# Down projections of two of the three hidden chunks as seven block products each pair of outputs

## The chip, the cores and the metric

One core of one Trainium2 chip runs the whole program. The metric is device time in microseconds (us). TensorE (PE) does the matrix products into PSUM; VectorE (DVE), ScalarE (ACT) and GpSimd (POOL) prepare operands and combine results; SyncE (SP) issues the loads. Each engine works through its own instructions in order and waits on semaphores that the others raise.

## What is computed

Two batches of 256 tokens (512 together) pass through two layers. Each layer has two SwiGLU blocks, called f = 0 and f = 1 here, with retention and differential attention between them. In float32:

```python
def _swiglu(x, wg, wu, wd):
    return (jax.nn.silu(x @ wg) * (x @ wu)) @ wd
...
h = x + 0.5 * _swiglu(_rmsnorm(x, ffn1_norm[l]), ffn1_wg[l], ffn1_wu[l], ffn1_wd[l])
```

The model width is 1024 (8 tiles of 128), the hidden width 2816 (22 tiles of 128).

## The kernel before

Activations lie transposed, with tokens along the free axis. Every float32 operand is split into a high part (an ACT copy to fp32r) and a low part (the difference to it), and one product is three matmuls: high by high, low weights and low activations by the other's high (`three`, L691 to L693).

The 22 hidden tiles of a SwiGLU go in chunks of 8, 8 and 6 (`CHUNKS`). For each chunk the kernel first makes the gated tiles and then adds their down projection to `h`. The first two tiles of a SwiGLU ("classic") are plain products over 512 tokens. Each of the other 20 is a "fast" tile: its gate and up products together are a 2 by 2 block product (gate or up by first or second half of the weights' rows, against two batches of tokens), done as seven block products of 256 tokens, Winograd's form of Strassen's scheme, in the order p1, p6, p2, p5, p7, p4, p3. That needs sums of weight blocks (T1 to T4), each of which has to be split into high and low again. For one fast tile POOL does five instructions: `lo_gate` (L594, low part of the gate weights), `differences` (L604, L606: T1 and T3), `lo_differences` (L613, their low parts) and `lo_b22` (L621). `lo_differences` needs the high parts from ACT (`hi_differences`, L1119), and that comes on ACT right after `copy_t1` (L1137), which waits for the differences:

```python
if i + 1 < n:
    copy_t1(l, f, c, i + 1)
    hi_differences(l, f, c, i + 1)
    hi_t2(l, f, c, i + 1)
    hi_b22(l, f, c, i + 1)
    if i + 2 < n:
        hi_gate(l, f, c, i + 2)
```

T2 and T4 go through DVE: `sum_t2`, ACT's `hi_t2`, and `lo_t` (L1607), for which p6 waits; then `sum_t4` (L1601), `hi_t4` (L1149) and `lo_t` again, for which p4 waits. DVE also adds the seven products up (`sum_c11` L1614 to `sum_c12` L1644), scales by the norm factor (`fast_gate`, L1650), and multiplies gate and up after ACT's silu (`fast_mult`, L1657; L1659 scales up's side); `hi_gated` (ACT, L1164) and `lo_gated` (DVE, L1588) split the result. Each engine's order of work is written out by hand; POOL is two tiles ahead of PE in it.

The down projection of a chunk is plain: for each of 8 outputs `down_part` takes 8 (or 6) weight tiles by 512 tokens, three matmuls each; DVE adds the output to `h` (`add_output`, L1542). POOL splits one 1024-wide unit for it (`lo`, L585, in two halves), and near the end of that stage it begins on the first tiles of the next chunk. During the down projection of chunk 1 of f = 0, DVE and ACT also compute the layer's small functions (`layer_functions`: decay tables and lambda, L1767 to L1831).

## Time and profile before

| what | before |
|---|---|
| median of 3 runs | 1902.07 us (1901.91 to 1903.26) |
| the profiled execution | 1902.16 us, of which the span of the trace is 1900.3 us |
| PE busy | 1882.2 us, 11550 matmuls, granted clock 0.998 |
| POOL, DVE, ACT busy | 1207.8, 1137.4, 906.3 us |
| a stage of eight fast tiles, and of a down projection of 8 tiles | 79.9 us, 44.5 us |

Busy time is a sum over instructions. A chain of waits can bound a stage in which no engine but PE is busy all the time, so the stages and the waits in them say more than the shares.

### The profile page before, as it was taken

The page shows a single profiled execution, that of the slowest core. Times are in us where ns is not written, and L with a number is a line of the kernel's source. Part 1 is how long each engine was busy: PE and PEld are TensorE (multiplying, and loading weights), DVE is VectorE, ACT ScalarE, POOL GpSimd, SP SyncE. Part 2 cuts the span into 40 slices and gives each one's busy share as a digit, 9 for nine tenths or more (in the row PEclk, how much of TensorE's full clock was granted, in tenths as well). Part 3 has the DMA queues.
Part 4 walks back from the last instruction along what each step waited for, and adds up shares of the span by engine and source line. Part 5 has one row for each costly group of instructions (what it writes and reads, how often), then busy time and mean ns, then how long its engine had stood idle before and what let it go on. Part 6 is the DMA issues. An engine that isn't in the chain of part 4 may idle for free.

```text
span 1900.3 us, 29706 instructions
## 1 busy us (share of the span) xinstructions
PE 1882.2 (99%) x11550; PEld 1677.2 (88%) x11550; DVE 1137.4 (60%) x1857; ACT 906.3 (48%) x1449; POOL 1207.8 (64%) x814
## 2 busy tenths in 40 slices
PE   9999999999999999999999999999999999999997
PEld 7989989888888989989889898998788889899896
...
GB/s 157 137 100 124 133 84 112 78 100 67 67 67 111 89 112 89 105 97 105 84 101 158 74 104 113 88 89 111 78 68 77 45 111 112 111 90 134 68 109 69
DMA packets 54999, 186.46 MB, mean 98 GB/s; under 512 B 6440, under 2 KB 7976, under 8 KB 54860
## 3 DMA queue, kind: packets, MB, share of 16 engines
...
q14 instruction: 47, 0.39, 0.1%
...
## 4 chain that ended last, share of the span: by engine, by line
PE 88%; POOL 6%; DVE 2%; ACT 2%; issue 1%; DMA 0%; SPq 0%; DVEq 0%; ACTq 0%; POOLq 0%
PE bank L691 17%; PE bank L693 17%; PE bank L692 17%; PE pair L691 9%; PE pair L693 9%; PE pair L692 9%; POOL w_lo L594 1%; PE pair L986 1%; POOL w_lo_x L613 1%; POOL w_lo L613 1%; PE pair L1014 1%; PE bank L971 1%; PE bank L1026 1%; PE bank L729 1%; PE bank L738 1%
## 5 line engine op out<-in xcount | busy, mean ns | idle before, releaser
L585 POOL TENSOR_TENSOR w_lo<-raw,w_hi 128x512 fp32r<-128x512 f32 (+1 forms) x240 | 315.6, 1340 | 384.9 <-ACT w_hi L1093 384.8
L691 PE MATMUL bank<-hg_hi,w_hi 128*128 128x256 f32 (+1 forms) x1396 | 447.0, 320 | 0.7 <-DVE bank L1575 0.7
L692 PE MATMUL bank<-hg_lo,w_hi 128*128 128x256 f32 (+1 forms) x1396 | 441.3, 316 | 0.0
L693 PE MATMUL bank<-hg_hi,w_lo 128*128 128x256 f32 (+1 forms) x1396 | 441.2, 316 | 0.0
L691 PEld LDWEIGHTS bank<-hg_hi,w_hi 128*128 128x128 f32 x1396 | 264.8, 190 | 22.0 <-issue 5.0
L692 PEld LDWEIGHTS bank<-hg_lo,w_hi 128*128 128x128 f32 x1396 | 265.0, 190 | 18.2 <-issue 1.2
L693 PEld LDWEIGHTS bank<-hg_hi,w_lo 128*128 128x128 f32 x1396 | 265.0, 190 | 17.6
L1093 ACT ACTIVATE w_hi<-raw 128x1024 fp32r<-128x1024 f32 (+1 forms) x120 | 124.2, 1035 | 264.3 <-PE bank L693 126.9
L1542 DVE SCALAR_TENSOR_TENSOR h<-pair,h 128x512 f32<-128x512 f32 x100 | 68.9, 690 | 259.4 <-PE pair L693 259.2
L691 PE MATMUL pair<-a_hi,w_hi 128*128 128x512 f32 x440 | 172.7, 393 | 1.9 <-issue 1.1
L693 PE MATMUL pair<-a_hi,w_lo 128*128 128x512 f32 x440 | 171.7, 390 | 0.0
L692 PE MATMUL pair<-a_lo,w_hi 128*128 128x512 f32 x440 | 171.3, 389 | 0.0
L613 POOL TENSOR_TENSOR w_lo_x<-raw,w_hi_x 128x1024 fp32r<-128x1024 f32 x40 | 96.6, 2415 | 86.4 <-ACT w_hi_x L1119 86.4
L691 PE MATMUL bank<-mix_hi,w_hi_x 128*128 128x256 f32 x480 | 135.9, 283 | 1.9 <-DVE u L1620 1.0
L613 POOL TENSOR_TENSOR w_lo<-raw_x,w_hi 128x1024 fp32r<-128x1024 f32 x40 | 96.5, 2413 | 63.1 <-ACT w_hi L1119 63.1
L691 PE MATMUL bank<-mix_hi,w_hi 128*128 128x256 f32 x480 | 135.3, 282 | 0.5 <-DVE w_lo L1607 0.5
L1160 ACT ACTIVATE bank<-bank 128x512 f32<-128x512 f32 x88 | 51.1, 581 | 176.9 <-DVE bank L1650 176.9
L693 PE MATMUL bank<-mix_hi,w_lo_x 128*128 128x256 f32 x480 | 135.3, 282 | 0.0
L692 PE MATMUL bank<-mix_lo,w_hi 128*128 128x256 f32 x480 | 135.1, 281 | 0.0
L692 PE MATMUL bank<-mix_lo,w_hi_x 128*128 128x256 f32 x480 | 134.9, 281 | 0.0
L693 PE MATMUL bank<-mix_hi,w_lo 128*128 128x256 f32 x480 | 134.5, 280 | 0.0
L594 POOL TENSOR_TENSOR w_lo<-raw_x,w_hi 128x1024 fp32r<-128x1024 f32 x40 | 96.5, 2414 | 17.8 <-ACT w_hi L1110 17.8
...
## 6 DMA issues: line engine op xcount, KB each, us to landing
...
```

The lines of the kernel that those rows point to most:

```text
L585: ins = pool.tensor_tensor(columns(lo_[:, part, :]), source[:, part.start * P:part.stop * P], columns(hi[:, part, :]).bitcast(F32), ALU.su ...
L594: pool.tensor_tensor(columns(lo_), raw_tiles(RAW_AT["t", m, 0], UT), columns(hi).bitcast(F32), ALU.subtract).then_inc(g_lo, 1)
L613: pool.tensor_tensor(columns(lo_).rearrange("p (a b) -> p a b", a=2), both, columns(hi).rearrange("p (a b) -> p a b", a=2).bitcast(F32), A ...
L691: pe.matmul(out, hi[:, 0, :], m_hi, start=first, stop=False)
L692: pe.matmul(out, hi[:, 0, :], m_lo, start=False, stop=False)
L693: return pe.matmul(out, lo_[:, 0, :], m_hi, start=False, stop=last)
L729: pe.matmul(outs[s], w_hi[:, s, k, :], hg_hi[:, k, :], start=k == 0, stop=False)
L738: pe.matmul(outs[s], w_hi[:, s, k, :], hg_lo[:, k, :], start=False, stop=False)
L971: last = pe.matmul(o_diff[:, b * SEQ:(b + 1) * SEQ], v[:, b * QT + kt, hd_n, :], a_t[:, kt, :], start=kt == 0, stop=kt == QT - 1)
L1093: act.activation(columns(hi), raw_tiles(RAW_AT["e", e], TILES_OF[e]), ACT.Copy).then_inc(hi_done, 1)
L1160: act.activation(gated, gated, ACT.Silu).then_inc(silu_done, 1)
L1542: dve.scalar_tensor_tensor(out=h[:, k, :], in0=product, scalar=half, in1=h[:, k, :], op0=ALU.mult, op1=ALU.add).then_inc(h_ready, 1)
```

## The change

The down projections of chunks 0 and 1 (`PAIRED = 2`) become block products too. Two outputs of 128 rows make a block ("d"), with the eight hidden tiles as even and odd halves: seven products of 256 tokens over four tiles, as for a fast tile ("t"). A SwiGLU is now one row of 28 blocks (`BLOCKS`): 6 t, 4 d, 8 t, 4 d, 6 t, handled by one loop on each engine. The last chunk's down projection stays plain.

- The loads bring the raw weights of a d block as they do for a t block, two units of 512 KB; ACT and POOL do the same weight sums and splits for it.
- The sums of the other operand, the gated tiles, are made on chip for each pair of an even and an odd tile: `copy_even` (ACT), `token_difference` and `gated_mixtures` (DVE), and their splits `hi_s14`, `hi_s2` (ACT), `lo_s14`, `lo_s2` (DVE).
- Up's side of the gated tiles of chunks 0 and 1 is no longer scaled by the norm factor; `pair_outputs` scales the outputs instead, with two instructions for the pair, and adds them to `h` with two more.
- The first d block of a chunk has an order of its own on PE (`opening_pair`), with three of four tiles of four products first.
- `layer_functions` moves from the down projection of chunk 1 into steps 2, 4, 5 and 8 of the attention stage, its exponentials on ACT to steps 3 and 6. The scaling of `h` by the last layer's norm (`scale_h`) moves to `former_output` in blocks 2 to 9.

```diff
...
+BLOCKS = []
+for _c in range(len(CHUNKS)):
+    BLOCKS += [("t", _c, _i) for _i in range(0 if _c else CLASSIC, CHUNKS[_c])]
+    if _c < PAIRED:
+        BLOCKS += [("d", _c, _q) for _q in range(KD // 2)]
+NB = len(BLOCKS)
...
-            def chunk_opening(l, f, c):
-                i = tiles_in(c)[0]
-                lo_gate(l, f, c, i)
-                differences(l, f, c, i)
-                if c == 0:
-                    lo_gate(l, f, c, i + 1)
-                lo_differences(l, f, c, i)
-                if c == 0:
-                    differences(l, f, c, i + 1)
-                lo_b22(l, f, c, i)
-                if c:
-                    lo_gate(l, f, c, i + 1)
-                    differences(l, f, c, i + 1)
             def ffn(l, f):
                 for e in range(E_DOWN):
                     lo(l, E_FFN[f] + e)
-                for c, n in enumerate(CHUNKS):
-                    chunk_opening(l, f, c)
-                    for i in tiles_in(c):
-                        if i + 1 < n:
-                            lo_differences(l, f, c, i + 1)
-                            lo_b22(l, f, c, i + 1)
-                        if i + 2 < n:
-                            lo_gate(l, f, c, i + 2)
-                            differences(l, f, c, i + 2)
-                        elif i + 2 == n:
-                            lo(l, down_unit(f, c, 0))
-                    for k in range(1, KD):
-                        lo(l, down_unit(f, c, k))
+                lo_gate(l, f, 0)
+                differences(l, f, 0)
+                lo_gate(l, f, 1)
+                lo_differences(l, f, 0)
+                differences(l, f, 1)
+                lo_b22(l, f, 0)
+                for b in range(NB):
+                    if b + 1 < NB:
+                        lo_differences(l, f, b + 1)
+                        lo_b22(l, f, b + 1)
+                    if b + 2 < NB:
+                        lo_gate(l, f, b + 2)
+                        differences(l, f, b + 2)
+                    elif b + 2 == NB:
+                        lo(l, down_unit(f, 0))
+                for k in range(1, KD):
+                    lo(l, down_unit(f, k))
...
+            def opening_pair(l, f, b):
+                m = index(f, b)
+                c = BLOCKS[b][1]
+                g, t13, x = FAST_SLOTS[b % 2]
+                early, late = range(KH - 1), range(KH - 1, KH)
+                def part(q, w, half, ks):
+                    fast_product(q, w, half, *operand("d", q), ks, first_p6 if q == 6 else None)
+                pe.wait_ge(g_lo, at(g_lo, l, m + 1))
+                pe.wait_ge(p1_copied, at(p1_copied, l, m))
+                pe.wait_ge(a_ready, at(a_ready, l, tile_of(f, c, UT - 2) + 1))
+                part(1, g, 0, range(KH))
+                pe.wait_ge(t13_lo, at(t13_lo, l, m + 1))
+                pe.wait_ge(c22_done, at(c22_done, l, m))
+                part(7, t13, 1, range(KH))
+                pe.wait_ge(u2_done, at(u2_done, l, m))
+                part(2, g, 1, early)
+                pe.wait_ge(s14_lo, at(s14_lo, l, mixture_index(f, c, JS - 2) + 1))
+                part(5, t13, 0, early)
+                pe.wait_ge(b22_lo, at(b22_lo, l, m + 1))
+                pe.wait_ge(c12_done, at(c12_done, l, m))
+                part(3, x, 1, early)
+                pe.wait_ge(x_lo, at(x_lo, l, 2 * m + 1))
+                pe.wait_ge(s2_lo, at(s2_lo, l, mixture_index(f, c, JS - 2) + 1))
+                part(6, x, 0, early)
+                pe.wait_ge(a_ready, at(a_ready, l, tile_of(f, c, UT - 1) + 1))
+                part(2, g, 1, late)
+                pe.wait_ge(s14_lo, at(s14_lo, l, mixture_index(f, c, JS - 1) + 1))
+                part(5, t13, 0, late)
+                part(3, x, 1, late)
+                pe.wait_ge(s2_lo, at(s2_lo, l, mixture_index(f, c, JS - 1) + 1))
+                part(6, x, 0, late)
+                pe.wait_ge(x_lo, at(x_lo, l, 2 * m + 2))
+                part(4, t4_slot(b), 0, range(KH))
...
+            def block_slot(l, f, b):
+                kind, c, i = BLOCKS[b - 1] if b else ("", 0, 0)
+                m = index(f, b)
+                paired = kind == "t" and c < PAIRED
+                if b == 0:
                     return
-                if i + 1 < n:
-                    copy_t1(l, f, c, i + 1)
-                    hi_differences(l, f, c, i + 1)
-                    hi_t2(l, f, c, i + 1)
-                    hi_b22(l, f, c, i + 1)
-                    if i + 2 < n:
-                        hi_gate(l, f, c, i + 2)
+                if kind == "t":
+                    silu(l, f, c, i)
+                copy_p1(l, f, b)
+                if paired and i % 2 == 0:
+                    copy_even(l, f, c, i)
+                if not first_pair(b):
+                    hi_t4(l, f, b)
+                if kind == "t":
+                    hi_gated(l, f, c, i)
+                if first_pair(b):
+                    hi_t4(l, f, b)
+                if paired and i % 2:
+                    hi_s14(l, f, c, i // 2)
+                    hi_s2(l, f, c, i // 2)
+                if l + f == 0 and b in BIAS_BLOCKS:
+                    bias_step(BIAS_BLOCKS.index(b))
+                if b + 1 < NB:
+                    copy_t1(l, f, b + 1)
+                    hi_differences(l, f, b + 1)
+                    hi_t2(l, f, b + 1)
+                    hi_b22(l, f, b + 1)
+                    if b + 2 < NB:
+                        hi_gate(l, f, b + 2)
...
+            def token_difference(l, f, c, i):
+                dve.wait_ge(even_copied, at(even_copied, l, mixture_index(f, c, i // 2) + 1))
+                dve.tensor_tensor(gated[:, SEQ:T], gated[:, 0:SEQ], even[:, SEQ:T], ALU.subtract).then_inc(s3_done, 1)
+            def gated_mixtures(l, f, c, i):
+                j = mixture_index(f, c, i // 2)
+                dve.wait_ge(act_ready, at(act_ready, l, tile_of(f, c, i) + 1))
+                if j:
+                    dve.wait_ge(s14_lo, at(s14_lo, l, j))
+                dve.tensor_tensor(s14[:, 0:SEQ], gated[:, SEQ:T], even[:, SEQ:T], ALU.add).then_inc(s1_done, 1)
+                dve.wait_ge(s1_done, at(s1_done, l, j + 1))
+                dve.tensor_tensor(even[:, 0:SEQ], even[:, 0:SEQ], s14[:, 0:SEQ], ALU.subtract).then_inc(s2_done, 1)
+                dve.wait_ge(s2_done, at(s2_done, l, j + 1))
+                dve.tensor_tensor(s14[:, SEQ:T], gated[:, 0:SEQ], even[:, 0:SEQ], ALU.add).then_inc(s4_done, 1)
+            def lo_s14(l, f, c, j):
+                dve.wait_ge(s14_hi, at(s14_hi, l, mixture_index(f, c, j) + 1))
+                dve.tensor_tensor(s14_l[:, j, :], s14, s14_h[:, j, :].bitcast(F32), ALU.subtract).then_inc(s14_lo, 1)
+            def lo_s2(l, f, c, j):
+                dve.wait_ge(s2_hi, at(s2_hi, l, mixture_index(f, c, j) + 1))
+                dve.tensor_tensor(s2_l[:, j, :], even[:, 0:SEQ], s2_h[:, j, :].bitcast(F32), ALU.subtract)\
+                    .then_inc(s2_lo, 1)
+            def pair_outputs(l, f, b):
+                m = index(f, b)
+                _, c, q = BLOCKS[b]
+                dve.wait_ge(c11_done, at(c11_done, l, m + 1))
+                dve.wait_ge(c21_done, at(c21_done, l, m + 1))
+                dve.wait_ge(c22_done, at(c22_done, l, m + 1))
+                dve.wait_ge(c12_done, at(c12_done, l, m + 1))
+                for out in (gated, odd_out):
+                    dve.scalar_tensor_tensor(out=out, in0=out, scalar=0.5, in1=norm(f), op0=ALU.mult, op1=ALU.mult)\
+                        .then_inc(out_scaled, 1)
+                for k, out in ((2 * q, gated), (2 * q + 1, odd_out)):
+                    dve.wait_ge(out_scaled, at(out_scaled, l, (f * PAIRED + c) * KD + k + 1))
+                    if l and f + c == 0:
+                        dve.wait_ge(scaled, at(scaled, l - 1, k + 1))
+                    dve.tensor_tensor(h[:, k, :], out, h[:, k, :], ALU.add).then_inc(h_ready, 1)
...
+            def block_slot(l, f, b):
+                kind, c, i = BLOCKS[b - 1] if b else ("", 0, 0)
+                paired = kind == "t" and c < PAIRED
+                following = 0 < b < NB - 1
+                opens = first_pair(b)
+                if kind == "t":
+                    fast_gate(l, f, b - 1)
+                    if paired and i % 2 == 0 and i > (0 if c else 2):
+                        lo_s14(l, f, c, i // 2 - 1)
+                        lo_s2(l, f, c, i // 2 - 1)
+                    fast_mult(l, f, b - 1)
+                elif kind == "d":
+                    pair_outputs(l, f, b - 1)
+                if paired and i % 2:
+                    gated_mixtures(l, f, c, i)
+                if b and not opens:
+                    lo_t(l, f, b, 1)
+                if paired and i % 2 == 0:
+                    token_difference(l, f, c, i)
+                if kind == "t":
+                    lo_gated(l, f, c, i)
+                if opens:
+                    lo_s14(l, f, c, i // 2)
+                    lo_s2(l, f, c, i // 2)
+                    lo_t(l, f, b, 1)
+                    sum_t2(l, f, b + 1)
+                    lo_t(l, f, b + 1, 0)
+                    sum_t4(l, f, b + 1)
+                    former_output(l, f, b)
+                sum_c11(l, f, b)
+                sum_u2(l, f, b)
+                if following and not opens:
+                    sum_t2(l, f, b + 1)
+                if b == 0:
+                    lo_s14(l, f, 0, 0)
+                    lo_s2(l, f, 0, 0)
+                sum_u43(l, f, b)
+                sum_c22(l, f, b)
+                if following and not opens:
+                    lo_t(l, f, b + 1, 0)
+                    sum_t4(l, f, b + 1)
+                if not opens:
+                    former_output(l, f, b)
+                sum_c21(l, f, b)
+                sum_c12(l, f, b)
...
```

On POOL, this is what stands after the last fast tile of chunk 0. Before, the units of the down projection follow (`w_lo<-raw_x,w_hi 128x512`, two instructions each), and then the first tile of chunk 1:

```order
L613 TENSOR_TENSOR w_lo_x<-raw,w_hi_x 128x1024
L621 TENSOR_TENSOR w_lo_x<-raw,w_hi_x 128x512
L585 TENSOR_TENSOR w_lo<-raw_x,w_hi 128x512 x4
L585 TENSOR_TENSOR w_lo<-raw,w_hi 128x512 x4
L585 TENSOR_TENSOR w_lo_x<-raw_x,w_hi_x 128x512 x4
L585 TENSOR_TENSOR w_lo<-raw,w_hi 128x512 x2
L585 TENSOR_TENSOR w_lo_x<-raw,w_hi_x 128x512 x2
L594 TENSOR_TENSOR w_lo<-raw_x,w_hi 128x1024
L604 TENSOR_TENSOR raw_x<-raw_x 128x512
L606 TENSOR_TENSOR raw_x<-raw_x 128x512
```

Now the five instructions of a block follow, the same for d and t, and so on for all 28 blocks:

```order
L657 TENSOR_TENSOR w_lo_x<-raw,w_hi_x 128x1024
L664 TENSOR_TENSOR w_lo_x<-raw,w_hi_x 128x512
L639 TENSOR_TENSOR w_lo<-raw_x,w_hi 128x1024
L649 TENSOR_TENSOR raw_x<-raw_x 128x512
L651 TENSOR_TENSOR raw_x<-raw_x 128x512
L657 TENSOR_TENSOR w_lo<-raw_x,w_hi 128x1024
L664 TENSOR_TENSOR w_lo<-raw_x,w_hi 128x512
```

The sixteen short instructions between two chunks are gone, and the group of five repeats without a break; its lines moved from L594, L604, L606, L613, L621 to L639, L649, L651, L657, L664.

On DVE, this is the row of work after the sums of one fast tile, from `sum_c12` to the next `sum_c11`. Before:

```order
L1644 TENSOR_TENSOR up<-bank,u 128x256
L1650 TENSOR_TENSOR bank<-bank,acc 128x512 [waits c21_done,c11_done]
L1657 TENSOR_TENSOR bank<-bank,up 128x512 [waits c12_done,c22_done,silu_done]
L1659 TENSOR_TENSOR bank<-bank,acc 128x512 [waits unscaled]
L1607 TENSOR_TENSOR w_lo<-bank,w_hi 128x512 [waits x_hi]
L1588 TENSOR_TENSOR a_lo<-bank,a_hi 128x512 [waits a_hi_done]
L1614 TENSOR_TENSOR bank<-bank,p_copy 128x256 [waits a_ready,p1_copied,p2_done]
```

Now, after an even tile (`s_l` are the low parts of the sums, `a_t` holds the copy of the even tile):

```order
L1765 TENSOR_TENSOR up<-bank,u 128x256
L1771 TENSOR_TENSOR bank<-bank,acc 128x512 [waits c21_done,c11_done]
L1805 TENSOR_TENSOR s_l<-pair,s_h 128x512 [waits s14_hi]
L1809 TENSOR_TENSOR s_l<-a_t,s_h 128x256 [waits s2_hi]
L1780 TENSOR_TENSOR bank<-bank,up 128x512 [waits c12_done,c22_done,silu_done]
L1714 TENSOR_TENSOR w_lo_x<-bank,w_hi_x 128x512 [waits x_hi]
L1789 TENSOR_TENSOR bank<-bank,a_t 128x256 [waits even_copied]
L1698 TENSOR_TENSOR a_lo<-bank,a_hi 128x512 [waits a_hi_done]
L1732 TENSOR_TENSOR bank<-bank,p_copy 128x256 [waits a_ready,p1_copied,p2_done]
```

The two low parts stand ahead of the multiplication, and the token difference stands ahead of `lo_gated`; the second scaling is gone.

## Rows read from the trace of the kernel before

**Rows 1.** The page: span, busy time by engine, the chain that ended last.

```profile
span 1900.3 us, 29706 instructions
...
PE 1882.2 (99%) x11550; PEld 1677.2 (88%) x11550; DVE 1137.4 (60%) x1857; ACT 906.3 (48%) x1449; POOL 1207.8 (64%) x814
...
PE 88%; POOL 6%; DVE 2%; ACT 2%; issue 1%; DMA 0%; SPq 0%; DVEq 0%; ACTq 0%; POOLq 0%
```

**Rows 2.** Busy time by stage (PE, PEld, DVE, ACT, POOL), layer 0, f = 0.

```profile
34.50:97.10 62.60, 61.01 (x505) 60.28 (x506) 49.12 (x90) 36.13 (x59) 49.80 (x31) 1.00 0.38 130
97.10:141.60 44.50, 44.35 (x195) 35.95 (x194) 10.28 (x16) 10.11 (x13) 25.70 (x18) 1.00 0.28 89
141.60:221.50 79.90, 79.90 (x674) 79.90 (x673) 57.82 (x104) 42.66 (x68) 63.95 (x39) 1.00 0.35 123
221.50:266.00 44.50, 44.35 (x195) 35.94 (x194) 23.71 (x51) 15.45 (x21) 25.55 (x18) 1.00 0.32 102
266.00:325.90 59.90, 59.90 (x505) 59.90 (x504) 42.41 (x76) 31.10 (x50) 47.44 (x31) 1.00 0.32 110
```

**Rows 3.** POOL in order of time, one fast tile of chunk 1.

```profile
164.49 1.30 POOL L604 TENSOR_TENSOR raw<-raw 128x512 f32<-128x512 f32 x1
165.86 1.30 POOL L606 TENSOR_TENSOR raw<-raw 128x512 f32<-128x512 f32 x1
168.85 2.41 POOL L613 TENSOR_TENSOR w_lo_x<-raw,w_hi_x 128x1024 fp32r<-128x1024 f32 x1 [1.69 <-ACT w_hi_x L1119]
171.23 1.29 POOL L621 TENSOR_TENSOR w_lo_x<-raw,w_hi_x 128x512 fp32r<-128x512 f32 x1
172.48 2.41 POOL L594 TENSOR_TENSOR w_lo<-raw_x,w_hi 128x1024 fp32r<-128x1024 f32 x1
175.03 1.30 POOL L604 TENSOR_TENSOR raw_x<-raw_x 128x512 f32<-128x512 f32 x1
```

**Rows 4.** ACT in order of time, in that tile.

```profile
167.19 0.60 ACT L1137 ACTIVATE bank<-raw 128x512 f32<-128x512 f32 x1 [1.37 <-POOL raw L606]
167.73 1.04 ACT L1119 ACTIVATE w_hi_x<-raw 128x1024 fp32r<-128x1024 f32 x1
```

**Rows 5.** PE in order of time, start of p6, last two tiles of chunk 0.

```profile
77.91 0.39 PE L691 MATMUL bank<-mix_hi,w_hi 128*128 128x256 f32 x1 [0.23 <-DVE w_lo L1607]
...
88.44 0.39 PE L691 MATMUL bank<-mix_hi,w_hi_x 128*128 128x256 f32 x1 [0.26 <-DVE w_lo_x L1607]
```

**Rows 6.** POOL in order of time, L613 of blocks 2 and 5, chunk 0.

```profile
55.46 2.41 POOL L613 TENSOR_TENSOR w_lo<-raw_x,w_hi 128x1024 fp32r<-128x1024 f32 x1 [1.70 <-ACT w_hi L1119]
...
87.06 2.41 POOL L613 TENSOR_TENSOR w_lo_x<-raw,w_hi_x 128x1024 fp32r<-128x1024 f32 x1 [1.69 <-ACT w_hi_x L1119]
```

**Rows 7.** DVE in order of time, after that last L613.

```profile
87.70 0.68 DVE L1607 TENSOR_TENSOR w_lo_x<-bank,w_hi_x 128x512 fp32r<-128x512 f32 x1
...
89.69 0.69 DVE L1650 TENSOR_TENSOR bank<-bank,acc 128x512 f32<-128x512 f32 x1
91.03 0.70 DVE L1657 TENSOR_TENSOR bank<-bank,up 128x512 f32<-128x512 f32 x1 [0.65 <-ACT bank L1160]
```

**Rows 8.** DVE instructions on SBUF operands alone beside POOL's, in order of time.

```profile
253.68 2.24 DVE L1831 SCALAR_TENSOR_TENSOR lam<-lam,pr 128x1 f32<-128x1 f32 x1
...
253.38 2.53 POOL L594 TENSOR_TENSOR w_lo<-raw_x,w_hi 128x1024 fp32r<-128x1024 f32 x1
...
373.96 3.34 DVE L1852 TENSOR_TENSOR cs<-cs,rms 128x512 f32<-128x512 f32 x2
```

**Rows 9.** ACT in order of time, block 2's opening in chunk 0.

```profile
51.97 0.60 ACT L1164 ACTIVATE a_hi<-bank 128x512 fp32r<-128x512 f32 x1 [0.72 <-DVE bank L1659]
53.80 0.60 ACT L1137 ACTIVATE bank<-raw_x 128x512 f32<-128x512 f32 x1 [1.23 <-POOL raw_x L606]
```

**Rows 10.** DVE in order of time, attention, step 3.

```profile
382.30 0.69 DVE L1944 TENSOR_TENSOR rg<-bank,rms 128x512 f32<-128x512 f32 x1 [4.27 <-PE bank L693]
```

More of the change, by code:

```diff
@@ L363, in build @@
-        unscaled = signal("unscaled", 2 * FAST)
+        p_done = {q: signal(f"p{q}_done", 2 * NB) for q in range(1, 8)}
+        g_hi = signal("g_hi", 2 * NB)
+        g_lo = signal("g_lo", 2 * NB)
+        t1_done = signal("t1_done", 2 * NB)
+        t13_done = signal("t13_done", 2 * NB)
+        t13_hi = signal("t13_hi", 2 * NB)
+        t13_lo = signal("t13_lo", 2 * NB)
+        b22_hi = signal("b22_hi", 2 * NB)
+        b22_lo = signal("b22_lo", 2 * NB)
+        t1_copied = signal("t1_copied", 2 * NB)
@@ L840, in classic_tiles, with fast_product @@
                     product(gate_up[1][s - 2], CLASSIC_SLOT[s], hg_hi, hg_lo, KD).then_inc(gu_done, 1)
-            def fast_product(q, w, half, m_hi, m_lo):
-                for k in range(KH):
-                    last = three(prod[q], (w, KH * half + k), m_hi[:, k, :], m_lo[:, k, :], k == 0, k == KH - 1)
-                last.then_inc(p_done[q], 1)
+            def fast_product(q, w, half, m_hi, m_lo, ks=range(KH), out=None):
+                for k in ks:
+                    last = three(prod[q] if out is None else out, (w, KH * half + k), m_hi[:, k, :], m_lo[:, k, :], k == 0, k == KH - 1)
+                if ks[-1] == KH - 1:
+                    last.then_inc(p_done[q], 1)
             def blocks_of(rows, half):
@@ L1130, in copy_t1, with hi_b22 @@
+            def hi_b22(l, f, b):
+                raw_wait(l, ("t", index(f, b), 1))
+                slot_free(l, f, b, 2, 3)
+                hi, _ = w_tiles(FAST_SLOTS[b % 2][2], KH, KH)
+                act.activation(columns(hi), raw_block(b, 1, 1), ACT.Copy).then_inc(b22_hi, 1)
+            def copy_t1(l, f, b):
+                m = index(f, b)
                 act.wait_ge(t13_done, at(t13_done, l, m + 1))
@@ L1156, in copy_p1, with copy_even, hi_s14, hi_s2 @@
                 act.activation(p1_copy[:, :], prod[1], ACT.Copy).then_inc(p1_copied, 1)
+            def copy_even(l, f, c, i):
+                j = mixture_index(f, c, i // 2)
+                act.wait_ge(act_ready, at(act_ready, l, tile_of(f, c, i) + 1))
+                if j:
+                    act.wait_ge(s2_lo, at(s2_lo, l, j))
+                act.activation(even, gated, ACT.Copy).then_inc(even_copied, 1)
+            def hi_s14(l, f, c, j):
+                act.wait_ge(s4_done, at(s4_done, l, mixture_index(f, c, j) + 1))
+                act.activation(s14_h[:, j, :], s14, ACT.Copy).then_inc(s14_hi, 1)
+            def hi_s2(l, f, c, j):
+                act.wait_ge(s2_done, at(s2_done, l, mixture_index(f, c, j) + 1))
+                act.activation(s2_h[:, j, :], even[:, 0:SEQ], ACT.Copy).then_inc(s2_hi, 1)
             def silu(l, f, c, i):
@@ new lines, in ffn @@
+                for b in range(NB):
+                    block_slot(l, f, b)
+                c, n = len(CHUNKS) - 1, CHUNKS[-1]
+                fast_gate(l, f, NB - 1)
+                fast_mult(l, f, NB - 1)
+                lo_gated(l, f, c, n - 1)
+                if f == 0:
+                    dve.wait_ge(par_in, at(par_in, l, 16 * 6))
+                for k in range(KD):
+                    add_output(l, down_output(f, k), k, down[k % 2], 0.5)
+                    if f == 0:
+                        lo_part(l, 1, k, par_at("mix_g", k))
+                        add_square(l, 0, k)
+                    else:
+                        if k < KD - 1:
+                            add_square(l, 2, k)
+                        if l == DEPTH - 1:
+                            continue
+                        lo_part(l, 3, k, next_gain[:, k:k + 1])
+                        add_next_square(l, KD, k, next_sq)
@@ L2001 @@
         for c, n in enumerate(CHUNKS):
-            w_dn[:, f, c, :, :, 0:n] = down[:, :, :, j:j + n]
+            ks = [*range(0, n, 2), *range(1, n, 2)] if c < PAIRED else [*range(n)]
+            w_dn[:, f, c, :, :, 0:n] = down[:, :, :, [j + k for k in ks]]
             j += n
```

667 lines of the change are left out of this document (328 added, 339 removed).

## The prediction

> **What bounds the kernel now.** I read the page first, then the busy time by stage, then the engines in order of time. The page [rows 1] shows a span of 1900.3 us; the chain that ended last runs through PE for 88% and POOL for 6%, while POOL is busy for only 1207.8 us. The stages [rows 2] show what PE needs. A down projection of 8 hidden tiles takes 44.50 us for 192 matmuls of 512 columns. Eight fast tiles take 79.90 us for 672 of 256 columns, 9.99 us a tile, and PE never idles there. The first chunk's six fast tiles take 62.60 us, where the last chunk's six take 59.90.
>
> The reader should ask why, and look at POOL in order of time [rows 3]. One tile costs POOL L613 2.41, L621 1.29, L594 2.41, L604 and L606 1.30 each: 8.7 us, under PE's 9.99. But L604 starts at 164.49 and the next one at 175.03: a round lasts **10.54 us**. The rest is a wait of 1.69 us on ACT, for L1119. ACT in turn [rows 4] waits for POOL's L606, and then runs L1137 and L1119 before POOL's L613 may start. So POOL and ACT form a closed loop, whose length does not depend on PE, and which is 0.55 us slower per tile than PE. In chunk 1 this costs nothing, as POOL comes into the chunk ahead and loses 0.55 us of its lead per tile. In chunk 0 there is no lead: PE waits at p6 of the last two tiles [rows 5], 77.91 and 88.44, 10.53 us apart, each time for DVE's L1607, the last link behind this loop. L613 of blocks 2 and 5 [rows 6] stand 31.60 us apart, three rounds of 10.53.
>
> **What the change removes.** Per SwiGLU two stages of 44.50 us go and eight blocks of 84 narrow matmuls come. At 9.99 us that is 39.95 instead of 44.50 us for each of the eight stages, a gain of 4.55 x 8 = 36.4 us, if PE remained the bound. [...]
>
> **What it takes away with them.** The down projection was where POOL got ahead: it was busy for 25.70 of those 44.50 us [rows 2]. Now a d block gives POOL and ACT the work of a fast tile, in the same order, so the loop goes round 28 times without a break. Nothing in it became shorter. L613 of block 2 starts at 55.46; from L613 of block 5 (87.06) to the end of the stage (97.10) PE needed 10.04 us while paced by the loop, and block 27 ends the same way. Block 27's L613 comes no earlier than 55.46 + 25 x 10.54 = 318.96, the stage ends no earlier than 329.0, where it ended at 325.90 before: **+3.1 us** per SwiGLU, 12.4 in all (the other three stand alike).
>
> **What it adds to the loop.** I put t = 0 at L613 of a round. Then [rows 3, 6, 7] POOL has L594 from 3.6 to 6.0, L606 ends at 8.84, and ACT's L1137 starts at 8.87. Before, ACT had nothing left to do by then. DVE scales the gate at 2.63, multiplies at 3.97 [rows 7].
>
> *Even tiles.* Between these, lo_s14 (0.7, from 3.3) and lo_s2 now stand. lo_s2 asks at 3.9 and is the only new instruction with both inputs in SBUF. What such an instruction meets is seen elsewhere [rows 8]: a scalar_tensor_tensor of one element took 2.24 us and ended with POOL's L594; two cs products on SBUF alone took 1.67 us each, where one with a PSUM input takes 0.7. So lo_s2 should be held to the end of POOL's L594 at 6.0 and end at 6.3. Behind it queue the multiplication (to 7.0), ACT's copy_even (7.6) and hi_t4 (8.1), DVE's L1607 (8.8) and token difference (9.2), ACT's hi_gated (9.75). Only then can ACT run copy_t1, at 9.65 instead of 8.87: +0.78 us to the round. Five even tiles per SwiGLU have lo_s2 in this place: **+3.9**. The Trainium skill, SBUF — State Buffer, section Who interferes with whom, has a DVE instruction with two SBUF inputs block against a GpSimd one that reads SBUF, for the whole instruction. By that rule the sum is the same; if no such blocking held on 256 elements, the even rounds would stay at 10.54 and the first rival's sum would stand.
>
> *Odd tiles* add three dependent sums of 0.45, hi_s14 and hi_s2 behind hi_gated, and end near 8.2: hidden in the wait before 8.87. *d blocks* add four DVE instructions of 0.7 (2.7 to 5.3) and drop the gated tile's work: hidden.
>
> *First d block of a chunk.* It follows an odd tile whose DVE runs 0.76 late from the even round: mixtures end at 6.8, hi_gated 7.4, hi_t4, hi_s14, hi_s2 at 8.7; then DVE's lo_s14 to 9.2, lo_s2 to 9.5, L1607 to 10.1. copy_t1 waits for that: 10.13 instead of 8.87, +1.26, twice: **+2.5**. PE, with its split order, ends this block at about 11.7 and recovers within three blocks.
>
> *Opening.* copy_even and a token difference enter the chain of tile 0 (+0.6 at block 1's L613); then tile 1's mixtures, lo_s14 and lo_s2 of the first pair and tile 2's copy and difference stand ahead of hi_gated, which started at 51.97 [rows 9] and should end at 56.0. ACT's L1137 had 1.23 us of waiting for POOL before it [rows 9]; it comes at 55.94 instead of 53.80: **+2.1**. That takes it that lo_s2 asks (49.05) just before POOL takes up L594; if after, it waits 2.1 us more.
>
> *Moved functions.* They are 13.4 us of DVE (23.71 less 10.28, [rows 2]), now in steps of attention in which DVE idles 4.27 us before a projection arrives [rows 10]. A step's share is up to 5 us; two banks lie between it and PE. I take 0; at most 2 us per layer. scale_h delays one first d block by 0.6.
>
> **Sum.** 4 x (3.1 + 3.9 + 2.5 + 2.1) + 0.6 = 47 us on the profiled 1902.16 us (which is the median, 1902.07, within 0.1): **1949 us**.
>
> **Rivals.**
> 1. *The loop binds, DVE's additions don't:* lo_s2 isn't held. Then even rounds cost nothing and the first d block follows a punctual DVE (+0.5). 4 x (3.1 + 1.0 + 2.1) = 25: 1927 us; if even the opening hides, 1914. For it: no 256-element case in the rows. Against: the one-element case was held.
> 2. *PE stays the bound (faster):* if the loop went round in 9.99 or less, all 36 us come: 1866 us. It would need 0.55 us off POOL's or ACT's part of it, from instructions that didn't change. Against: the rounds of 10.54 in chunk 1 [rows 3] and of 10.53 in chunk 0 [rows 6], where PE already waits for the loop.
> 3. *More is held:* the opening's lo_s2 falls behind POOL's L594 (4 x 2.1) or attention's functions delay a projection (2 x 2): 1958 to 1965 us.
>
> **How the numbers follow.** Forecast (1940 to 1956) 0.50; rival 1 (1913 to 1939) 0.28; rival 3 (1957 to 1968) 0.12; rival 2 0.07; nothing to be seen 0.02. The range must leave out no more than 0.2: rival 2, the lowest end of rival 1 and the upper part of rival 3 fall out, which makes it 1918 to 1961. A change under 0.2% (3.8 us) can't be told from none here. Faster 0.07, same 0.02, slower 0.91.
>
> **What would show it.** POOL's second line of a block (L649 after) should come every 10.54 us through t and d blocks alike, 11.3 after even tiles, 11.8 at the first d block, and never faster. PE should idle about 0.5 us per block, before p6, released by DVE's L1714, and more before p4 after even tiles. L1809 should last about 2.4 us in even rounds. Blocks of 9.99 us, or no idle on PE, would make the prediction wrong at its root; L1809 at 0.4 us would make it too high by some 22 us.

## The result, and the profile after

The changed kernel took **1955.14 us** (median; 1954.95 to 1956.98) against 1902.59 us for the kernel before: a ratio of 1.028, 95% interval 1.0268 to 1.0292, 52.6 us slower. The forecast was 1949 us, in a range of 1918 to 1961. The profiled execution, 1956.98 us, is 1.8 us above the other three. Its stretch ahead of the first fast tile is 0.8 us longer than before.

The page of the changed kernel, its span and the busy time by engine, as in [rows 1]:

```profile
span 1955.2 us, 33344 instructions
...
PE 1874.3 (96%) x12702; PEld 1714.3 (88%) x12702; DVE 1410.2 (72%) x2381; ACT 1019.3 (52%) x1701; POOL 1320.4 (68%) x846
```

PE is busy for 7.9 us less than before, and the span is 54.9 us longer. PE's share fell from 99% to 96%, and the next engine, DVE, is at 72%, so the time went into waits. (A part of them counts as busy: chunk 1's tiles below show 82.22 us of PE, where the same products took 79.90 before.) Busy time by stage (from to, length, then PE, PEld, DVE, ACT, POOL), layer 0, f = 0, which answers to [rows 2]:

```profile
35.33:102.52 67.19, 61.99 (x504) 60.42 (x505) 56.95 (x103) 39.61 (x67) 49.79 (x30) 1.00 0.34 113
102.52:145.39 42.87, 40.95 (x339) 40.17 (x337) 31.92 (x62) 19.70 (x32) 33.97 (x20) 1.00 0.31 104
145.39:232.65 87.26, 82.22 (x675) 80.38 (x673) 70.32 (x125) 47.84 (x81) 69.25 (x41) 1.00 0.31 107
232.65:275.49 42.84, 40.95 (x339) 40.17 (x337) 31.89 (x62) 19.74 (x32) 33.94 (x20) 1.00 0.34 117
275.49:338.47 62.98, 61.54 (x507) 60.31 (x505) 46.36 (x85) 32.82 (x54) 51.81 (x33) 1.00 0.31 100
```

The d stages did get shorter, 42.87 and 42.84 us for 44.50. The stages of fast tiles, which do the same products as before, lost more: 62.60 to 67.19, 79.90 to 87.26, 59.90 to 62.98. The same view over whole pieces, first the four SwiGLUs from their first fast tile to the end of chunk 2's tiles, then the two stretches between (plain down projection, attention, classic tiles):

```profile
35.33:338.47 303.14, 287.64 (x2353) 281.44 (x2353) 237.44 (x432) 159.72 (x264) 238.76 (x142) 1.00 0.32 108
640.07:941.33 301.26, 286.99 (x2354) 281.17 (x2353) 234.39 (x425) 158.02 (x262) 237.53 (x142) 1.00 0.30 98
1000.26:1306.32 306.06, 287.29 (x2354) 281.26 (x2352) 242.54 (x436) 158.29 (x263) 242.38 (x142) 1.00 0.30 100
1607.88:1908.82 300.94, 286.96 (x2354) 281.16 (x2352) 234.37 (x425) 158.01 (x262) 236.17 (x141) 1.00 0.29 98
338.47:640.07 301.60, 300.44 (x1382) 245.56 (x1381) 191.39 (x268) 152.72 (x264) 151.09 (x112) 1.00 0.25 81
1306.32:1607.88 301.56, 300.40 (x1383) 245.56 (x1382) 190.78 (x268) 152.76 (x264) 153.12 (x113) 1.00 0.25 81
```

Before, these took 291.39, 289.20, 290.06, 289.14, 300.52 and 300.52 us. So the SwiGLUs lost 11.75, 12.06, 16.00 and 11.80 us and the stretches between 1.08 and 1.04: 53.7 of the 54.9.

**The round.** POOL in order of time in chunk 1, an even round (in which DVE finishes an even tile) and an odd one (L657 was L613, L639 was L594, L651 was L606):

```profile
177.28 2.39 POOL L657 TENSOR_TENSOR w_lo_x<-raw,w_hi_x 128x1024 fp32r<-128x1024 f32 x1 [1.69 <-ACT w_hi_x L1211]
...
180.89 2.40 POOL L639 TENSOR_TENSOR w_lo<-raw_x,w_hi 128x1024 fp32r<-128x1024 f32 x1
...
184.79 1.27 POOL L651 TENSOR_TENSOR raw_x<-raw_x 128x512 f32<-128x512 f32 x1
188.55 2.40 POOL L657 TENSOR_TENSOR w_lo<-raw_x,w_hi 128x1024 fp32r<-128x1024 f32 x1 [2.48 <-ACT w_hi L1211]
...
199.07 2.42 POOL L657 TENSOR_TENSOR w_lo_x<-raw,w_hi_x 128x1024 fp32r<-128x1024 f32 x1 [1.70 <-ACT w_hi_x L1211]
```

From 188.55 to 199.07 is the old round, 10.52 us, with the old wait of 1.70 us for ACT. From 177.28 to 188.55 it is 11.27, with a wait of 2.48. What came between is seen on DVE and ACT. DVE in order of time, in the same even round:

```profile
181.10 2.47 DVE L1809 TENSOR_TENSOR s_l<-a_t,s_h 128x256 fp32r<-128x256 f32 x1
183.49 0.69 DVE L1780 TENSOR_TENSOR bank<-bank,up 128x512 f32<-128x512 f32 x1
```

ACT in order of time, there:

```profile
184.21 0.60 ACT L1254 ACTIVATE a_t<-bank 128x512 f32<-128x512 f32 x1 [2.71 <-DVE bank L1780]
...
186.40 0.60 ACT L1275 ACTIVATE a_hi<-bank 128x512 fp32r<-128x512 f32 x1 [1.10 <-DVE bank L1789]
186.89 0.60 ACT L1228 ACTIVATE bank<-raw_x 128x512 f32<-128x512 f32 x1
```

`lo_s2` (L1809) asked at 181.10, when POOL had just begun L639, and lasted 2.47 us, until POOL's instruction was over. The multiplication (L1780), `copy_even` (L1254) and `hi_gated` (L1275) followed it, and `copy_t1` (L1228) began at 186.89 without a wait of its own, though POOL's L651 was done at 186.06. PE waits for the low parts that DVE makes last (L1714): 0.26 us ahead of p6, whose wait comes from the old loop before this `lo_s2` had begun, and 1.45 ahead of p4, whose L1714 stands behind `lo_s2`, the multiplication and ACT's `hi_t4`:

```profile
178.66 0.38 PE L724 MATMUL bank<-mix_hi,w_hi_x 128*128 128x256 f32 x1 [0.26 <-DVE w_lo_x L1714]
186.08 0.38 PE L724 MATMUL bank<-hg_hi,w_hi_x 128*128 128x256 f32 x1 [1.45 <-DVE w_lo_x L1714]
```

L657 of blocks 2, 6, 7 and 27, POOL in order of time, layer 0, f = 0:

```profile
58.47 2.40 POOL L657 TENSOR_TENSOR w_lo<-raw_x,w_hi 128x1024 fp32r<-128x1024 f32 x1 [2.96 <-ACT w_hi L1211]
...
102.08 2.40 POOL L657 TENSOR_TENSOR w_lo<-raw_x,w_hi 128x1024 fp32r<-128x1024 f32 x1 [2.48 <-ACT w_hi L1211]
...
114.16 2.40 POOL L657 TENSOR_TENSOR w_lo_x<-raw,w_hi_x 128x1024 fp32r<-128x1024 f32 x1 [3.25 <-ACT w_hi_x L1211]
...
328.44 2.40 POOL L657 TENSOR_TENSOR w_lo_x<-raw,w_hi_x 128x1024 fp32r<-128x1024 f32 x1 [1.69 <-ACT w_hi_x L1211]
```

The first d block's round is 12.08 us. The 25 rounds from block 2 to block 27 take 269.97 us: 18 of 10.52, five of 11.28 and two of 12.08 make 269.9. The stage then ends 10.03 us after the last L657.

**Attention.** Of the 1.0 us, 0.94 is one wait, in the step that holds the decay tables. DVE in order of time:

```profile
413.18 1.46 DVE L2011 TENSOR_SCALAR decay<-o_r,lg 128x384 f32<-128x384 f32 x1
414.67 1.53 DVE L2014 SCALAR_TENSOR_TENSOR decay<-o_d,lg,decay 128x384 f32<-128x384 f32 x1
...
417.11 0.68 DVE L2140 TENSOR_TENSOR acc<-bank,rms 128x512 f32<-128x512 f32 x1
417.71 0.74 DVE L2086 SCALAR_TENSOR_TENSOR dkq<-dkq,lam,s 128x512 f32<-128x512 f32 x1
```

PE in order of time, there:

```profile
418.50 1.13 PE L1079 MATMUL pair<-dkq 64*128 64x256 f32 x8 [0.94 <-DVE dkq L2086]
```

The normed projection (L2140, L2086) stands behind eight instructions of decay tables; the scores wait 0.94 us for it.

**Layer 1's first SwiGLU** lost 4.2 us more than the others. `scale_h` (L1654), once in each of blocks 2 to 9, is work that they lack. DVE in order of time:

```profile
1046.99 1.24 DVE L1654 SCALAR_TENSOR_TENSOR h<-h,fin_gain,rms 128x512 f32<-128x512 f32 x1
```

POOL in order of time, beside it:

```profile
1046.39 1.30 POOL L664 TENSOR_TENSOR w_lo<-raw_x,w_hi 128x512 fp32r<-128x512 f32 x1
1047.65 2.85 POOL L639 TENSOR_TENSOR w_lo<-raw,w_hi 128x1024 fp32r<-128x1024 f32 x1
```

`scale_h` takes 1.24 us where the one that fell in POOL's idle time in a run below took 0.74, and POOL's L639, at 2.85 instead of 2.40, is held in its turn. Rounds there last 10.9 to 11.7 us, the first d block's 13.2. In the four rounds behind it the hold of POOL is the price: its L664 takes 1.71 to 1.76 us instead of 1.30, and those rounds 10.94 to 11.00 instead of 10.52.

### The profile page after: what moved, and what is told of

It is laid out like the page before. It is cut to its first block and busy times, and to the rows that moved or that the text cites. A ratio compares the mean times of both kernels' runs of the same rounds, so it can differ in the third digit from the quotient of the medians.

```text
span 1955.2 us, 33344 instructions
## 1 busy us (share of the span) xinstructions
PE 1874.3 (96%) x12702; PEld 1714.3 (88%) x12702; DVE 1410.2 (72%) x2381; ACT 1019.3 (52%) x1701; POOL 1320.4 (68%) x846
## 5 line engine op out<-in xcount | busy, mean ns | idle before, releaser
L630 POOL TENSOR_TENSOR w_lo<-raw,w_hi 128x512 fp32r<-128x512 f32 (+1 forms) x192 | 253.7, 1345 | 285.8 <-ACT w_hi L1186 285.8
L657 POOL TENSOR_TENSOR w_lo_x<-raw,w_hi_x 128x1024 fp32r<-128x1024 f32 x56 | 134.7, 2405 | 117.0 <-ACT w_hi_x L1211 117.0
L657 POOL TENSOR_TENSOR w_lo<-raw_x,w_hi 128x1024 fp32r<-128x1024 f32 x56 | 134.6, 2404 | 115.2 <-ACT w_hi L1211 115.2
L1186 ACT ACTIVATE w_hi<-raw 128x1024 fp32r<-128x1024 f32 (+1 forms) x96 | 98.8, 1029 | 148.2 <-PE bank L726 120.1
L639 POOL TENSOR_TENSOR w_lo<-raw_x,w_hi 128x1024 fp32r<-128x1024 f32 x56 | 135.6, 2422 | 17.4 <-ACT w_hi L1203 17.4
L724 PE MATMUL bank<-a_hi,w_hi 128*128 128x256 f32 (+1 forms) x448 | 135.7, 303 | 4.9 <-POOL w_lo L657 3.3
L639 POOL TENSOR_TENSOR w_lo<-raw,w_hi 128x1024 fp32r<-128x1024 f32 x56 | 135.8, 2425 | 1.0 <-ACT w_hi L1203 1.0
L725 PE MATMUL bank<-a_lo,w_hi 128*128 128x256 f32 (+1 forms) x448 | 133.4, 298 | 0.0
L726 PE MATMUL bank<-a_hi,w_lo 128*128 128x256 f32 (+1 forms) x448 | 133.3, 298 | 0.0
```

The costliest lines, as they stand in the source:

```text
L630: ins = pool.tensor_tensor(columns(lo_[:, part, :]), source[:, part.start * P:part.stop * P], columns(hi[:, part, :]).bitcast(F32), ALU.su ...
L639: pool.tensor_tensor(columns(lo_), raw_tiles(RAW_AT["t", m, 0], UT), columns(hi).bitcast(F32), ALU.subtract).then_inc(g_lo, 1)
L657: pool.tensor_tensor(columns(lo_).rearrange("p (a b) -> p a b", a=2), both, columns(hi).rearrange("p (a b) -> p a b", a=2).bitcast(F32), A ...
L724: pe.matmul(out, hi[:, 0, :], m_hi, start=first, stop=False)
L725: pe.matmul(out, hi[:, 0, :], m_lo, start=False, stop=False)
L726: return pe.matmul(out, lo_[:, 0, :], m_hi, start=False, stop=last)
```

## The experiments

The theory: POOL and ACT form a closed loop (POOL's differences, ACT's `copy_t1` and `hi_differences`, POOL's `lo_differences`), which now runs 28 rounds without a break, and `lo_s2` held by POOL makes some rounds longer. The rival: the 273 us of work that DVE gained set the round, and POOL's wait only follows.

**1. `hi_differences` ahead of `copy_t1`.**

```diff
-                    copy_t1(l, f, b + 1)
                     hi_differences(l, f, b + 1)
+                    copy_t1(l, f, b + 1)
```

> Theory (the loop POOL differences, ACT copy_t1, ACT hi_differences, POOL lo_differences sets the round): hi_differences, now ahead of copy_t1 on ACT, leaves out copy_t1's 0.60 us and its wait for DVE's lo_t. The round falls from 10.53 to 9.93, under PE's 9.99, so PE bounds: 26 rounds x 0.54 x 4 = 56 us, the held rounds (5 x 0.75 + 2 x 1.55) x 4 = 27 us and 4 us of layer 1 go: 1955 - 87 = 1868 us (1862 to 1890). Rival (DVE's added work, 273 us more than before, sets the round, and POOL only waits for it): little changes, 1945 to 1956 us.

Measured: 1909.82 us, 1.0038 of before (1.0024 to 1.0051), 45 us less than the changed kernel from two lines of ACT's order. DVE's work is unchanged, so the rival falls. The size was off: the time lies outside both ranges. POOL in order of time, an odd, an even and an odd round:

```profile
169.67 2.41 POOL L657 TENSOR_TENSOR w_lo_x<-raw,w_hi_x 128x1024 fp32r<-128x1024 f32 x1 [1.17 <-ACT w_hi_x L1211]
...
180.44 2.41 POOL L657 TENSOR_TENSOR w_lo<-raw_x,w_hi 128x1024 fp32r<-128x1024 f32 x1 [1.92 <-ACT w_hi L1211]
...
190.51 2.41 POOL L657 TENSOR_TENSOR w_lo_x<-raw,w_hi_x 128x1024 fp32r<-128x1024 f32 x1 [1.17 <-ACT w_hi_x L1211]
```

The odd round (180.44 to 190.51) is 10.07 us, most are 10.01 to 10.03, about PE's own 9.99 and no less. The even round is still 10.77, because ACT works in order and comes to `hi_differences` only behind `hi_gated`.

**2. The low parts of the sums in their own odd round.**

```diff
                 if kind == "t":
                     fast_gate(l, f, b - 1)
-                    if paired and i % 2 == 0 and i > (0 if c else 2):
-                        lo_s14(l, f, c, i // 2 - 1)
-                        lo_s2(l, f, c, i // 2 - 1)
                     fast_mult(l, f, b - 1)
...
-                if opens:
+                if paired and i % 2:
                     lo_s14(l, f, c, i // 2)
                     lo_s2(l, f, c, i // 2)
+                if opens:
                     lo_t(l, f, b, 1)
```

> lo_s14 and lo_s2 of every pair but the first move from the next even round (ahead of the multiplication) to their own odd round, behind lo_gated, where POOL waits for ACT. Theory (lo_s2 is held because POOL's lo_gate runs beside it): L1809's successor lasts 0.4 instead of 2.5 us, the even rounds fall from 11.28 to 10.53, the first d block from 12.08 to 11.3: 4 x (5 x 0.75 + 2 x 0.78) = 21 us, 1934 us (1930 to 1940); the loop at 10.53 stays. Rival (the even rounds are long by the number of DVE's instructions, not by the hold): the same instructions stand one round earlier, no gain: 1951 to 1958 us.

Measured: 1937.48 us, 17.7 less than the changed kernel, with the same instructions. DVE in order of time:

```profile
193.01 1.22 DVE L1809 TENSOR_TENSOR s_l<-a_t,s_h 128x256 fp32r<-128x256 f32 x1
```

POOL in order of time, around it:

```profile
185.09 2.41 POOL L657 TENSOR_TENSOR w_lo<-raw_x,w_hi 128x1024 fp32r<-128x1024 f32 x1 [1.70 <-ACT w_hi L1211]
...
192.65 1.30 POOL L651 TENSOR_TENSOR raw<-raw 128x512 f32<-128x512 f32 x1
195.64 2.40 POOL L657 TENSOR_TENSOR w_lo_x<-raw,w_hi_x 128x1024 fp32r<-128x1024 f32 x1 [1.69 <-ACT w_hi_x L1211]
```

All rounds of chunk 1 are 10.5 us, the even ones too. `lo_s2` is now held for 0.8 us by the last of POOL's differences, behind which POOL idles; nobody waits for it. The first d block's round came down from 12.08 to 11.45. So it isn't the number of DVE's instructions. The run took both low parts off the chain and so doesn't by itself part the hold from their own 1.1 us; the rows above do: `copy_t1` was 0.83 us late, and the hold is 2.0 of L1809's 2.47 us (0.44 where it wasn't held), so without it they would have been hidden.

**3. POOL's `lo_b22` behind the differences of the next block.**

```diff
                         lo_differences(l, f, b + 1)
-                        lo_b22(l, f, b + 1)
                     if b + 2 < NB:
                         lo_gate(l, f, b + 2)
                         differences(l, f, b + 2)
-                    elif b + 2 == NB:
+                    if b + 1 < NB:
+                        lo_b22(l, f, b + 1)
+                    if b + 2 == NB:
```

> Only POOL's order changes: lo_b22 of a block stands behind the differences of the next, in the 1.69 us in which POOL waited for ACT. Theory (closed loop of POOL and ACT): the round falls from 10.53 by 1.29 to 9.24, under PE's 9.99; PE bounds, as in the run with hi_differences first: 1868 us (1860 to 1890). Rival (DVE sets the round): DVE's and ACT's work is untouched, so 1950 to 1957 us.

Measured: 2014.78 us, 60 us slower than the changed kernel. Neither theory had that. POOL in order of time:

```profile
298.75 1.29 POOL L664 TENSOR_TENSOR w_lo<-raw_x,w_hi 128x512 fp32r<-128x512 f32 x1
300.48 2.40 POOL L657 TENSOR_TENSOR w_lo_x<-raw,w_hi_x 128x1024 fp32r<-128x1024 f32 x1 [0.45 <-ACT w_hi_x L1212]
305.01 2.41 POOL L639 TENSOR_TENSOR w_lo<-raw_x,w_hi 128x1024 fp32r<-128x1024 f32 x1 [2.12 <-ACT w_hi L1204]
...
310.18 1.27 POOL L664 TENSOR_TENSOR w_lo_x<-raw,w_hi_x 128x512 fp32r<-128x512 f32 x1
```

SP's queue in order of time, in that round:

```profile
300.06 0.80 SPq L536 DMA_DIRECT2D raw_x<-in_w_gu  x2
```

ACT in order of time, there:

```profile
303.87 1.06 ACT L1204 ACTIVATE w_hi<-raw_x 128x1024 fp32r<-128x1024 f32 x1 [2.46 <-DMA raw_x<-in_w_gu]
```

The wait for `hi_differences` did fall, from 1.69 to 0.45 us. But `lo_b22` is also what hands the raw buffer to the next load. Its end at 300.04 starts the load (300.06), the load lands for `hi_gate` (303.87), then come `lo_gate` (305.01), the differences and the next `lo_b22` (310.18): another closed loop, through the load, of mostly 10.9 to 11.0 us (11.4 in the round shown). That is not the larger part of the loss. Some 40 of the 60 us lie in the eight d stages, 47.2 to 48.7 us instead of 42.8 to 45.1. In the first d block of each, PE waits 3.7 to 4.3 us for the late `lo_b22` itself, as in this line of PE:

```profile
251.56 0.58 PE L725 MATMUL bank<-s_h,w_hi 128*128 128x256 f32 x1 [4.34 <-POOL w_lo L664]
```

Around the end of each of these waits the granted clock of TensorE falls to 0.50, the lower of its two levels (1.2 GHz), for 3.4 to 6.8 us. Busy time behind that line, with the granted clock as the third number from the end:

```profile
252.00:256.00 4.00, 4.00 (x21) 4.00 (x21) 1.79 (x3) 1.65 (x3) 2.39 (x1) 0.50 0.73 266
```

In the changed kernel the clock stays at 1.00 there. The run shows that a late operation of POOL, with no more work anywhere, sets the time; it doesn't test the old loop's length, since it put a longer one in its place.

**4. The kernel before, with `hi_differences` first** (the edit of run 1 in its code).

> The kernel before, with hi_differences ahead of copy_t1 on ACT. Theory: the loop bound only its four first chunks, which took 62.55, 60.36, 61.17 and 60.33 us instead of 59.9: 4.8 us go, 1898 us (1896.5 to 1899.5). Rival (the waits of chunk 0 come from DVE or from loads): 1902 to 1903 us.

Measured: 1900.46 us, 0.999 of before (0.9981 to 0.9999), between the two forecasts and inside neither. The four first chunks went from 62.55, 60.36, 61.17 and 60.33 us to 61.97, 59.93, 60.47 and 59.93. The waits ahead of p6 in the last two tiles of chunk 0 [rows 5] are gone, so these were the loop's. But of the first chunk's 2.65 us over 59.9 that is only 0.6; a wait of 1.0 us for DVE's `sum_u2` in the opening stayed.

**5. Runs 1 and 2 together.**

> hi_differences ahead of copy_t1 and lo_s14, lo_s2 in their own odd round, together. Theory: with hi_differences first alone, rounds were 10.02 but even rounds still 10.77, since ACT reaches hi_differences only behind hi_gated, which waits for the held lo_s2; with the lows moved these 5 x 0.75 x 4 = 15 us go and part of the first d block: 1909.8 - 15 = 1895 us (1885 to 1897). Rival (the even rounds are long by ACT's copy_even and DVE's token difference themselves, and what the lows cost was a gap in the old loop only): 1905 to 1910 us.

Measured: 1894.49 us, 0.996 of before (0.9945 to 0.9975). Busy time by stage, layer 0, f = 0:

```profile
36.96:101.14 64.18, 61.32 (x505) 60.36 (x506) 53.35 (x104) 39.85 (x68) 50.93 (x30) 1.00 0.35 118
101.14:143.35 42.21, 40.72 (x339) 40.13 (x337) 32.79 (x63) 21.32 (x35) 35.63 (x22) 1.00 0.33 112
143.35:223.26 79.91, 79.91 (x675) 79.91 (x674) 63.94 (x125) 47.84 (x81) 68.76 (x41) 1.00 0.33 114
```

PE is the bound of chunk 1 again: 79.91 us, not a gap, with all the additions on DVE in place. `lo_s2` takes 0.41 to 0.47 us everywhere. What is left over 9.99 us a block lies in the opening (64.18 for 59.9) and around the first d block, behind which the next block's p6 waits for DVE's `sum_u2`:

```profile
114.77 0.36 PE L724 MATMUL bank<-s_h,w_hi_x 128*128 128x256 f32 x1 [1.00 <-DVE u L1740]
```

In layer 1's first SwiGLU, with `scale_h`, the first d stage takes 44.44 us; there PE waits 1.25 us for `lo_gated` (L1698), and its granted clock is 0.57 from 1044 to 1048 us.

**6. Run 5, with `hi_differences` and `lo_differences` in two halves each,** so that POOL need not wait for ACT.

```diff
             def hi_differences(l, f, b):
-                act.wait_ge(t13_done, at(t13_done, l, index(f, b) + 1))
+                act.wait_ge(t1_done, at(t1_done, l, index(f, b) + 1))
                 slot_free(l, f, b, 1, 5 if after_first_pair(b) else 7)
...
+                for half in range(2):
+                    if half:
+                        act.wait_ge(t13_done, at(t13_done, l, index(f, b) + 1))
+                    act.activation(hi[:, half * KH * P:(half + 1) * KH * P], raw_block(b, half, 0), ACT.Copy)\
+                        .then_inc(t13_hi, 1)
```

> As the former, and hi_differences and lo_differences are split in a T1 half and a T3 half each, so that POOL never waits for ACT: its round falls from 10.02 to about 8.9. Theory (the loop's 10.02 equals PE's 9.99, so no lateness of an opening or a first d block is ever made good; a shorter loop makes it good): every chunk after its opening goes at 9.99 a block, 4 x 6 us less than the former: about 1872 us (1862 to 1884). Rival (what is left is not the loop, but DVE, the opening order or PE itself): within 4 us of the former.

Measured: 1900.61 us, 6 us more than run 5. The theory was wrong on what was left. Chunks 1 and 2 take 79.91 and 59.93 us in both runs, the first d stage 42.2 in both, and the second 40.97 for 41.28: a shorter loop buys next to nothing once PE is the bound. The openings got worse, 66.44 us for 64.18, for a reason that the forecast had named. DVE in order of time, in the opening:

```profile
48.99 2.53 DVE L1813 TENSOR_TENSOR s_l<-a_t,s_h 128x256 fp32r<-128x256 f32 x1
```

POOL in order of time, there:

```profile
48.82 2.41 POOL L639 TENSOR_TENSOR w_lo<-raw_x,w_hi 128x1024 fp32r<-128x1024 f32 x1
```

POOL came to L639 some 0.2 us before the opening's `lo_s2`, and held it for 2.1 us; in the changed kernel `lo_s2` came first there and took 0.44.

**7. The halves alone,** in the changed kernel, with `copy_t1` still ahead of them.

> The changed kernel with hi_differences and lo_differences in a T1 half and a T3 half each, copy_t1 still ahead of them: POOL's wait for ACT holds copy_t1 and half of the highs, some 1.2 us instead of 1.69, and two short POOL instructions take 0.1 more than the long one. Theory (closed loop): rounds of 10.1 to 10.2 instead of 10.53, the even and first d rounds longer by 0.75 and 1.55 as before: 1955 - 4 x 26 x 0.37 = 1916 us (1908 to 1925). Rival (the gain with hi_differences first came from its freedom of DVE's lo_t, not from a shorter loop; here copy_t1 still waits for lo_t): 1950 to 1957 us.

Measured: 1937.42 us, 17.7 less than the changed kernel and 21 more than the theory's 1916, outside both ranges. POOL in order of time, one round:

```profile
302.31 2.56 POOL L658 TENSOR_TENSOR w_lo_x<-raw,w_hi_x 128x512 fp32r<-128x512 f32 x2 [1.26 <-ACT w_hi_x L1214]
...
312.54 2.55 POOL L658 TENSOR_TENSOR w_lo<-raw_x,w_hi 128x512 fp32r<-128x512 f32 x2 [1.27 <-ACT w_hi L1214]
```

The wait fell from 1.69 to 1.27 and the round to 10.23 to 10.26, some 0.27 less, not 0.37; `copy_t1` is still behind `lo_t`. From block 2 to block 27 this makes 263.7 us for 270.0 (25 x 0.25), of which the opening gave back 1.6. The round follows the loop's length, and the freedom of `lo_t` isn't needed for that.

**8. Other places for `scale_h` and the decay tables,** in the changed kernel.

```diff
...
-                    former_output(l, f, b)
+                former_output(l, f, b)
                 sum_c11(l, f, b)
...
-                if not opens:
-                    former_output(l, f, b)
...
+                    if t == 6:
+                        layer_functions(l, 2, range(HEADS // 2, HEADS))
```

> The changed kernel, but scale_h stands ahead of sum_c11, where POOL waits for ACT, and two of the four decay tables move from step 5 to step 6 of attention, their exponentials to step 7. Theory (scale_h and the tables, on SBUF operands alone, are held beside POOL's work and delay the loop and a projection's norm): layer 1's first SwiGLU loses its 4 us over the other layer's, each attention stage its 1.05 us: 1955.1 - 6 = 1949 us (1947.5 to 1951). Rival (they cost what DVE works on them, 8 x 1.2 and 5 us, wherever they stand): 1954 to 1957 us.

Measured: 1950.18 us. Layer 1's first SwiGLU took 302.85 us for 306.06, the other layer's 302.92, and each stretch with attention 300.59 for 301.6. Most of both prices belongs to the place, not to the work.

**9. Runs 6 and 8 together.**

> Split halves, hi_differences first, early lows and the places of scale_h and the decay tables together. Theory: the run with split halves less 2 us of attention and up to 4 of layer 1's first SwiGLU: 1867 us (1858 to 1880), 1.8% under the kernel before. Rival (the DVE, now at 72%, becomes the bound once the loop is gone): 1885 to 1895 us.

Measured: 1902.18 us, outside both ranges. The stretches with attention were again 1.0 us shorter each, but layer 1's first chunk now took 69.24 us where run 6 had 66.31. `scale_h`, which took 0.74 us at three of its first five places in run 8, now took 1.8 us at four of them: with the loop gone, POOL no longer idles in that place.

**10. Run 5, with two decay tables one step later and a lighter opening** (`sum_t4` of block 1 behind `sum_u2` of block 0, the first `lo_s14` one round later).

> hi_differences first and early lows, two decay tables moved from step 5 to step 6 of attention (exponentials in step 7), and in the opening sum_t4 of block 1 behind sum_u2 of block 0 and the first lo_s14 one round later. Theory: 1894.5 less 2 us of attention (as the run with the two places showed) and 0.6 us at each of four openings, where PE waits 1.5 us for sum_u2: 1890 us (1886 to 1892.5), 0.6% under the kernel before. Rival (the opening's time is set by DVE's whole work, wherever its parts stand): 1892 to 1894 us.

Measured: **1891.99 us**, 0.9947 of before (0.9934 to 0.996), the best of these. Attention gave its 2 us. The opening gave nothing, 64.17 us: PE's wait for `sum_u2` fell from 1.5 to 1.2 us, and its next one, for p4's `lo_t`, rose from 0.4 to 0.8. That fits the rival, that DVE's whole work sets the opening (DVE is busy for 13.8 of the 15 us from 38 to 53); no run with less work there tested it.

## Why the prediction was right, and where it missed

- *The loop without a break* (+3.1 per SwiGLU): right in kind, a little too high. Rounds of 10.52 us ran through t and d blocks alike; with block 2 and the end of the stage as they stood, they make 25 x 10.525 + 10.03 = 273.2 us, +2.7 over the former 270.45. Runs 1 and 7 shortened the loop in two ways and the time followed.
- *What bounds the kernel before*: partly wrong. The text put the first chunk's 62.60 us down to the loop; run 4 took the loop's waits away and 61.97 was left.
- *Even rounds*: +0.75 for +0.78, five times, by the chain that was worked out (`lo_s2` to 183.57, `copy_t1` 0.83 late). First rival (1927 us, `lo_s2` not held) falls by L1809's 2.47 us; 18 of the 20 in even rounds lasted 2.47 to 2.50, the two in layer 1 behind `scale_h` 2.0. The Trainium skill's rule (SBUF — State Buffer, section Who interferes with whom), that a DVE instruction with two SBUF inputs blocks against a GpSimd one that reads SBUF, agrees with these rows: 2.47 us beside POOL's L639, 0.44 in the opening ahead of it. It also says that whoever issues first gets the ports for its whole instruction; POOL's L639 at 2.85 us behind `scale_h` agrees.
- *First d block*: +1.26 forecast, +1.55 measured, twice.
- *Opening*: +2.14 forecast, +2.2 measured (from PE's first fast matmul to block 2's lo_differences 23.14 us for 20.94). These four terms give 2.7 + 3.75 + 3.1 + 2.2 = 11.75, which is the first SwiGLU's loss. That the forecast's 11.6 came so near is partly luck: the loop's 0.4 too much and the first d blocks' 0.6 too little nearly cancel.
- *Moved functions*: mis-sized. Attention was taken at 0, "at most 2" per layer; it cost 1.05 each. `scale_h` was taken at 0.6 for one block; it stood in eight blocks, read SBUF only, and cost 4.2. The rule that made `lo_s2` dear was not applied to it, nor to the decay tables. These 5.7 us are nearly all of the distance from 1949 to 1955.
- *Third rival* (1958 to 1965 us): its two halves were not alike. The opening's `lo_s2` fell ahead of POOL's L639 (0.44 us), as the forecast took it. The delayed projection did come, at half its price; by the prediction's own numbers that half alone makes 1949 + 4 = 1953 us, inside the forecast's 1940 to 1956 and not in this rival's range.
- *Second rival* (1866 us if PE stayed the bound): the mechanism that would free it was real, its price was not. With the loop out of the way (run 5) PE still loses 7.8 us of a SwiGLU, 287.5 against 28 x 9.99 = 279.7, in the opening and at the two first d blocks.
